# Neighborhood attention in a three-block kernel: when Q and K are turned, how far apart the steps of a task lie, and which engine scales the exponentials

## What was changed

Five things. (1) Q is turned after chunk 2 and K after half of chunk 4, all into banks Y to Y+3, and the four conversions that fall there come before or after the copies of K. (2) A task's turn comes three steps after its scores, its value product four, and the tasks have six buffers for the exponentials in place of three. (3) GpSimd, not VectorE, multiplies the exponentials by the reciprocals (`na_pool`). (4) The projection work between the steps is spread otherwise: six halves of a unit at steps 0, 1, 2, 3, 5, 6 and eight quarters at 10 to 17; chunk 5 leaves PSUM at step 8, not 5. (5) The wait for window values is split by pairs of windows, and the output parts are done one step later. The buffers are NEXW = 6; `turn_bank` is gone at its three users; the diff's parts that only hand the new functions on are left out. The core of it:

```diff
@@ -138,7 +138,7 @@
         win = aux[:, 4096:4608].rearrange("p (w k) -> p w k", w=4)
         vwin = aux[:, 4096:8192].rearrange("p (w c) -> p w c", w=4)
         qB = qo[:].rearrange("p (a w k) -> p a w k", a=8, w=4)
-        exw = ex[:, :, 0, :].rearrange("p b (q k) -> p b q k", q=2)
+        exw = ex[:].rearrange("p b c (q k) -> p (b c) q k", q=2)
         aTw = aT[:].rearrange("p b (d q) k -> p b d q k", d=2)[:, :, 0]
         gates = aux[:, 0:4096].rearrange("p (t c) -> p t c", t=NT)
         bgate = aux[:, 4096:6144]
@@ -207,7 +207,8 @@
         s_scr = sem("scratch_written")
         s_win = sem("window_mask_landed")
         s_ilv = sem("rpb_interleaved")
-        s_vw = sem("window_values_landed")
+        s_vw = [sem(f"window_values_landed{i}") for i in range(4)]
+        s_ri = sem("row_reciprocals")
         s_qtd = sem("qT_second_head_ready")
         s_qte = sem("qT_first_head_ready")
         s_nab = sem("bias_landed")
@@ -809,6 +810,19 @@
             if ii[-1] == 1:
                 last.then_inc(s_used, 1)
 
+        def part_quarter(pe, n0, r, u, at):
+
+
+            pe.wait_ge(s_lo, RING + n0 + u + 1)
+            j, s, i, t = u % 2, slot(n0 + u), at // 2, at % 2
+            pe.wait_ge(s_xl, XB[r] + 2 * j + i + 1)
+            k, c, o = 2 * j + i, slice(t * P, (t + 1) * P), ps[:, Y + 2 * t]
+            nc.tensor.matmul(o, xhi[:, k, c], whi[:, s, i], start=k == 0, stop=False)
+            nc.tensor.matmul(o, xhi[:, k, c], wlo[:, s, i], start=False, stop=False)
+            last = nc.tensor.matmul(o, xlo[:, k, c], whi[:, s, i], start=False, stop=False)
+            if at == 3:
+                last.then_inc(s_used, 1)
+
         def end_rows(pe, n0, r, nr):
 
             pe.wait_ge(s_xl, XB[r] + (5 if r == 6 else 4))
@@ -833,9 +848,6 @@
         def keys(kind, t):
 
             return t + 1 if kind == "b2" else NT
-
-        def turn_bank(kind, bk):
-            return (Z + 2, Z + 3, Y + 1, Y + 3)[bk] if kind == "na" else Y + bk
 
         def qk_turn(pe, m, kind, which):
 
@@ -848,7 +860,7 @@
                 for p in (2 * bk, 2 * bk + 1):
                     c0 = qk_cols(kind, p)[which]
                     for t in range(NT):
-                        o = ps[:, turn_bank(kind, bk), (p % 2) * S + t * P:(p % 2) * S + (t + 1) * P]
+                        o = ps[:, Y + bk, (p % 2) * S + t * P:(p % 2) * S + (t + 1) * P]
                         ins = nc.tensor.transpose(o, qkv[:, t, c0:c0 + P], ident)
                 ins.then_inc(s_qt, 1)
 
@@ -1109,7 +1121,7 @@
             for w in range(4):
                 for r in range(GR):
                     p0 = (r % 2) * GW + NW[w] // 4
-                    sp.dma_start(vwin[r::GR, w, c], qkv[p0:p0 + 32, r // 2, 2 * D + c.start:2 * D + c.stop]).then_inc(s_vw, 16)
+                    sp.dma_start(vwin[r::GR, w, c], qkv[p0:p0 + 32, r // 2, 2 * D + c.start:2 * D + c.stop]).then_inc(s_vw[2 * half + w // 2], 16)
 
         def na_pe(pe, between):
             b = NTASK
@@ -1138,14 +1150,14 @@
                 if i >= 2:
                     pe.wait_ge(s_ate, b + i - 1)
                 for q in range(2):
-                    ins = nc.tensor.transpose(ps[:, Y + 1 + 2 * (i % 2), q * P:(q + 1) * P], exw[:, i % NEX, q], ident)
+                    ins = nc.tensor.transpose(ps[:, Y + 1 + 2 * (i % 2), q * P:(q + 1) * P], exw[:, i % NEXW, q], ident)
                 ins.then_inc(s_at, 1)
 
             def pv(i):
                 p, t = TASKS[i]
                 pe.wait_ge(s_ate, b + i + 1)
-                if i in (0, 8):
-                    pe.wait_ge(s_vw, 16 * 16 * (i // 8 + 1))
+                if i % 8 < 2:
+                    pe.wait_ge(s_vw[i // 8 * 2 + i % 8], 16 * 8)
                 if t == 0 and p >= 2:
                     pe.wait_ge(s_xl, XB[6] + p - 1)
                 for q in range(2):
@@ -1154,14 +1166,14 @@
                                            start=True, stop=True)
                 ins.then_inc(s_pv, 1)
 
-            for i in range(NTASK + 3):
+            for i in range(NTASK + 4):
                 if i < NTASK:
                     scores(i)
                 between(i)
-                if 2 <= i < NTASK + 2:
-                    turn(i - 2)
-                if i >= 3:
-                    pv(i - 3)
+                if 3 <= i < NTASK + 3:
+                    turn(i - 3)
+                if i >= 4:
+                    pv(i - 4)
 
         def head_rows(hh, p):
             rows = slice(hh * HD, (hh + 1) * HD)
@@ -1186,12 +1198,19 @@
                 ins = nc.vector.tensor_tensor(token_rows(xlo, rows, p), o, token_rows(xhi, rows, p).bitcast(F32), ALU.subtract)
             ins.then_inc(s_xl, 1)
 
+        def na_pool(pool):
+            for i in range(NTASK):
+                p, t = TASKS[i]
+                pool.wait_ge(s_ri, i + 1)
+                nc.gpsimd.tensor_tensor(exw[:, i % NEXW], exw[:, i % NEXW],
+                                        ri[:, t, 2 * p:2 * p + 2].unsqueeze(2).broadcast_to([P, 2, P]), ALU.mult).then_inc(s_a, 1)
+
         def na_act(act, n0, between):
             b = NTASK
-            for i in range(NTASK + 2):
+            for i in range(NTASK + 3):
                 between(i)
-                if i >= 2:
-                    j = i - 2
+                if i >= 3:
+                    j = i - 3
                     act.wait_ge(s_at, b + j + 1)
                     if j >= 2:
                         act.wait_ge(s_pv, b + j - 1)
@@ -1200,10 +1219,10 @@
                     p, t = TASKS[i]
                     act.wait_ge(s_mx, b + i + 1)
                     for q in range(2):
-                        nc.scalar.activation(exw[:, i % NEX, q], exw[:, i % NEX, q], ACT.Exp, bias=nmx[:, i % 2, q:q + 1],
+                        nc.scalar.activation(exw[:, i % NEXW, q], exw[:, i % NEXW, q], ACT.Exp, bias=nmx[:, i % 2, q:q + 1],
                                              accum_out=rs[:, t, 2 * p + q:2 * p + q + 1]).then_inc(s_ex, 1)
-                if i >= 5 and i % 2 == 1:
-                    na_out_act(act, n0, (i - 5) // 2)
+                if i >= 6 and i % 2 == 0:
+                    na_out_act(act, n0, (i - 6) // 2)
             na_out_act(act, n0, 7)
 
         def na_dve(dve, steps, between):
@@ -1213,22 +1232,21 @@
                 if i < NTASK:
                     p, t = TASKS[i]
                     dve.wait_ge(s_sc, b + i + 1)
-                    if i >= NEX:
-                        dve.wait_ge(s_at, b + i - 2)
-                    steps.done(nc.vector.tensor_tensor(exw[:, i % NEX], ps[:, Z + i % 2, 0:2 * P].rearrange("p (q k) -> p q k", q=2),
+                    if i >= NEXW:
+                        dve.wait_ge(s_at, b + i - NEXW + 1)
+                    steps.done(nc.vector.tensor_tensor(exw[:, i % NEXW], ps[:, Z + i % 2, 0:2 * P].rearrange("p (q k) -> p q k", q=2),
                                                        nab[:, p, 2 * t:2 * t + 2], ALU.add))
                     if i >= 2:
                         dve.wait_ge(s_ex, 2 * (b + i - 1))
-                    nc.vector.tensor_reduce(nmx[:, i % 2], exw[:, i % NEX], AX_X, ALU.max, negate=True).then_inc(s_mx, 1)
+                    nc.vector.tensor_reduce(nmx[:, i % 2], exw[:, i % NEXW], AX_X, ALU.max, negate=True).then_inc(s_mx, 1)
                 if i >= 1:
                     j = i - 1
                     p, t = TASKS[j]
                     dve.wait_ge(s_ex, 2 * (b + j + 1))
-                    steps.done(nc.vector.reciprocal(ri[:, t, 2 * p:2 * p + 2], rs[:, t, 2 * p:2 * p + 2]))
-                    nc.vector.tensor_tensor(exw[:, j % NEX], exw[:, j % NEX],
-                                            ri[:, t, 2 * p:2 * p + 2].unsqueeze(2).broadcast_to([P, 2, P]), ALU.mult).then_inc(s_a, 1)
-                if i >= 6 and i % 2 == 0:
-                    na_out_dve(dve, (i - 6) // 2)
+                    nc.vector.reciprocal(ri[:, t, 2 * p:2 * p + 2], rs[:, t, 2 * p:2 * p + 2]).then_inc(s_ri, 1)
+                if i >= 7 and i % 2 == 1:
+                    na_out_dve(dve, (i - 7) // 2)
+            na_out_dve(dve, 5)
             between(NTASK + 1)
             na_out_dve(dve, 6)
             na_out_dve(dve, 7)
@@ -1471,6 +1489,7 @@
             pool.wait_ge(s_rx, 5)
             nc.gpsimd.memset(qB[0:HD, :, :, HD:P], 0.0).then_inc(s_kz, 1)
             nc.gpsimd.memset(qB[HD:P, :, :, 0:HD], 0.0).then_inc(s_kz, 1)
+            na_pool(pool)
             post_pool(pool, steps, 4, 1.0)
             pre_pool(pool, steps, 5)
             post_pool(pool, steps, 5, 0.5)
@@ -1514,25 +1533,33 @@
             ffn_act(act, 0, n["f0"], 0)
             post_act(act, 0, 1, n["f0"] + 65, 0.5, 1, gainA(0, 2), 1)
 
+            def na_qkv_act(n0, r):
+                for e in range(4):
+                    tops_act(act, n0 + UP * e)
+                    evac_act(act, 1, n0, e, r, IN_ORDER)
+                    if e == 2:
+                        na_q_act(act)
+                tops_act(act, n0 + UP * 4, range(2))
```

(98 more changed lines are left out.)

## What the kernel has to compute

```python
def _neighborhood_attention(h, w_in, w_out, rpb):
    q, k, v = jnp.split(h @ w_in, 3, axis=-1)
    # reshaped to (b, rows=4, GRID_W=64, heads=16, 64)
    ...
    col_start = jnp.clip(cols - kw // 2, 0, GRID_W - kw)          # kw = 16
    col_idx = col_start[:, None] + jnp.arange(kw)[None, :]
    def row_step(r):
        k_win, v_win = k_band[:, :, col_idx], v_band[:, :, col_idx]
        ...
        sc = jnp.einsum('bqhd,brqjhd->bhqrj', q_row, k_win).astype(jnp.float32) * scale
        sc = sc + bias.astype(jnp.float32)[None]
        p = jax.nn.softmax(sc.reshape(b, nh, GRID_W, kh * kw), axis=-1)
        return jnp.einsum('bhqrj,brqjhd->bqhd', p.reshape(sc.shape), v_win)
    ...
    return o @ w_out
```

## The kernel as it stood

| what | value |
|---|---|
| median of 3 runs | 1407.54 us (1406.1 to 1408.18) |
| the profiled execution, its own time | 1408.91 us |
| its span | 1407.1 us |
| granted TensorE clock, mean | 0.998 |
| TensorE busy | 1383.7 us (98%) |
| VectorE busy | 874.1 us (62%) |
| ScalarE busy | 752.5 us (53%) |
| GpSimd busy | 108.5 us (8%) |
| chain that ended last, TensorE's share | 94% |
| last chunks, turns and the 16 tasks | from about 757 to 809 us |

### Profiler output for the unedited kernel

How to read it: one execution, slowest core, us unless ns; L and a number is a source line. 1 busy time by engine, 2 the same in 40 slices (tenths; PEclk the granted TensorE clock), 3 DMA queues, 4 the chain that set the end, 5 groups by cost and what they waited for, 6 DMA issues and landing times.

```text
span 1407.1 us, 20415 instructions
## 1 busy us (share of the span) xinstructions
PE 1383.7 (98%) x6556; PEld 1146.2 (81%) x6556; DVE 874.1 (62%) x1231; ACT 752.5 (53%) x1292; POOL 108.5 (8%) x168
## 2 busy tenths in 40 slices
PE   8999999999999999999999899999999999999998
PEld 6888888878888888888887788888888898888887
DVE  5555566777555566555566866555667876675564
ACT  6444455566444455444465764444555575565553
POOL 2322210011000000000010000000013000000000
PEclk9999999999999999999999999999999999999999
DMA  8866737315655647556565336556565523555551
GB/s 274 254 206 197 220 129 255 115 46 173 213 182 188 201 135 226 192 184 191 179 204 176 113 118 224 184 191 198 181 219 173 171 75 105 188 182 187 185 184 45
DMA packets 192565, 248.43 MB, mean 177 GB/s; under 512 B 17127, under 2 KB 130035, under 8 KB 192384
## 3 DMA queue, kind: packets, MB, share of 16 engines
q1 hardware_dynamic: 189472, 243.40, 54.6%
q0 software_dynamic: 2928, 4.31, 1.3%
q10 hardware_dynamic: 112, 0.05, 0.0%
HBM read 244.40 MB, written 1.18 MB: 175 GB/s over the span
## 4 chain that ended last, share of the span: by engine, by line
PE 94%; DVE 3%; ACT 2%; issue 1%; DMA 0%; ACTq 0%; DVEq 0%
PE ps L287 25%; PE ps L289 25%; PE ps L288 25%; PE ps L317 2%; PE ps L324 2%; PE ps L314 2%; PE ps L667 1%; PE ps L899 1%; PE ps L376 1%; PE ps L378 1%; PE ps L339 1%; PE ps L377 1%; ACT whi L272 1%; DVE wlo L280 1%; PE ps L935 1%
## 5 line engine op out<-in xcount | busy, mean ns | idle before, releaser
L280 DVE TENSOR_TENSOR wlo<-raw,whi 128x1024 fp32r<-128x1024 f32 x450 | 546.4, 1226 | 347.6 <-ACT whi L272 347.0
L272 ACT CAST whi<-raw 128x1024 fp32r<-128x1024 f32 x450 | 468.9, 1051 | 323.3 <-PE ps L289 312.9
L287 PE MATMUL ps<-whi,xhi 128*128 128x512 f32 x1196 | 471.2, 394 | 0.3 <-DVE xlo L480 0.3
L289 PE MATMUL ps<-whi,xlo 128*128 128x512 f32 x1196 | 466.7, 390 | 0.0
L288 PE MATMUL ps<-wlo,xhi 128*128 128x512 f32 x1196 | 466.7, 390 | 0.0
L289 PEld LDWEIGHTS ps<-whi,xlo 128*128 128x128 f32 x1196 | 225.2, 188 | 47.3
L287 PEld LDWEIGHTS ps<-whi,xhi 128*128 128x128 f32 x1196 | 225.5, 189 | 46.1 <-issue 0.5
L288 PEld LDWEIGHTS ps<-wlo,xhi 128*128 128x128 f32 x1196 | 225.4, 188 | 45.8
L287 PE MATMUL ps<-whi,thi 128*128 128x512 f32 x384 | 154.0, 401 | 0.0
L289 PE MATMUL ps<-whi,tlo 128*128 128x512 f32 x384 | 150.2, 391 | 0.0
L288 PE MATMUL ps<-wlo,thi 128*128 128x512 f32 x384 | 149.7, 390 | 0.0
(11 more groups left out here) (209 smaller groups left out, 1234.4 us busy)
## 6 DMA issues: line engine op xcount, KB each, us to landing
raw<-in_ffn_wg_dram SPq DMA_DIRECT2D x176, 256.0 KB, 2.9
raw<-in_ffn_wu_dram SPq DMA_DIRECT2D x176, 256.0 KB, 3.1
raw<-in_ffn_wd_dram SPq DMA_DIRECT2D x176, 256.0 KB, 3.0
raw<-in_w_ffn_up_dram SPq DMA_DIRECT2D x88, 256.0 KB, 3.7
raw<-in_w_in_dram SPq DMA_DIRECT2D x80, 256.0 KB, 3.3
raw<-in_diff_w_in_dram SPq DMA_DIRECT2D x48, 256.0 KB, 3.2
raw<-in_na_w_in_dram SPq DMA_DIRECT2D x48, 256.0 KB, 3.2
raw<-in_w_ffn_down_dram SPq DMA_DIRECT2D x44, 256.0 KB, 3.2
```

The source lines that it names most:

```text
L272: nc.scalar.copy(whi[:, s], raw[:, s]).then_inc(s_hi, 1)
L280: nc.vector.tensor_tensor(wlo[:, s], raw[:, s], whi[:, s].bitcast(F32), ALU.subtract).then_inc(s_lo, 1)
L287: nc.tensor.matmul(outs[t], ahi[:, c], whi[:, s, i], start=start, stop=False)
L289: last = nc.tensor.matmul(outs[t], alo[:, c], whi[:, s, i], start=False, stop=stop)
```

## Forecast, written ahead of the run

TensorE was taken to bound the whole kernel; 5.9 us of its idle time and 2.3 us of lowered clock made 8.2 us at stake, half kept as gain: 1407.5 - 4.2 = 1403.3 us, range 1400.3 to 1407.3.

## Measured

New time over old: 0.9984, so close to no change.

The changed kernel took 1406.84 us (median of 20 runs, 1404.98 to 1407.55) against 1409.38 us (20 runs, 1405.84 to 1412.87) for the one before: a ratio of 0.9984, 95% interval 0.9977 to 0.9990. By the ratio that is 2.3 us less (1.4 to 3.2), by the two medians 2.5, where 4.2 us were forecast. It lies in the range that was given, but within 0.2% of the kernel before, for which the forecast had a chance of 0.24 only. The profiled execution's span is 1405.0 us against 1407.1.

What follows compares the result with a forecast made beforehand.

Steps and rivals of the forecast that it cites:

- the size of the second wait: Second half's window-value transfers, started at step 8, needed at steps 12 and 13: 1 to 2 us of TensorE waiting.
- the case of a slower kernel: Second half's value transfers 5 us late, clock dips again, GpSimd's operations delay turns: near 1410 us; slower by over 0.2%, chance 0.10.
- K turned sooner: At 762 to 769 us, TensorE's 1.8 us wait for the last turned K and the dip behind it should go.
- GpSimd in VectorE's place: Neighborhood attention steps: VectorE loses 16 multiplies of 424 ns; one more step between scores and turn covers GpSimd's 744 ns.
- What was at stake: TensorE's 5.9 us idle and 2.3 us of lowered clock at 762-769, 781-787 and 805-811 us: 8.2 us, half kept as gain.

## Afterwards

### Why the gain was half of the forecast

**The main cause.** The changed kernel gains 2.3 us and not more because the gather of the window values, the operands of its value products, starts 4.3 and 3.5 us later than before for the two halves of the heads, while the products that need it come sooner (the one that needs the second half's last transfer could start at 794.96 us in place of 795.46). TensorE waits 1.65 and 2.90 us for gathered values, and behind the longer wait its granted clock is 0.72 in the mean of 6 us, which costs 6 x 0.28 = 1.7 us. With half of the gather left out the changed kernel was 5.4 us faster (1401.29 against 1406.71 us) and had neither the waits nor the low clock; with the whole gather, but chunk 5 (the second half's values) copied out of PSUM one step sooner, it was 3.5 us faster (1403.24 us). In the kernel before, leaving out half of the gather changed nothing (ratio 0.9998).

**The step that failed: the size of the second wait.** I put "1 to 2 us of waiting" at each half of the gather, with its 16 transfers issued 594 ns apart. The first wait was 1.65 us. The second was 2.90, and the clock behind it made it 4.6, about 3 us over my term; the forecast missed by 1.9 us (4.2 against 2.3). Two things were missed. The larger is the clock, 1.7 us: the dip behind a wait was put only into the case of a slower kernel, though the trace of before showed one behind its wait of 1.8 us (0.87 and 0.86 from 762 to 775 us). The other is the start. I counted from step 8, at which chunk 5 is copied out of PSUM, with steps of some 1.9 us. The scores of that step began at 782.70 us, but the first transfer was issued at 785.96, since ScalarE first did an output part, a unit's conversion, a copy and an exponential of step 7; that is 3.3 us late, of which longer steps (2.1 us each from there to the fourteenth scores) gave some back. With chunk 5 copied one step sooner the first transfer went out at 783.72, the wait was 0.7 us and the clock stayed up.

**K turned sooner: right.** I said that the wait of 1.8 us for the last turned K and the dip behind it would go. The wait is now 0.55 us and the clock 1.00 from 762 to 775 us. By the rows that is 1.3 us of idle time and 7 x 0.13 + 6 x 0.14 = 1.75 us of clock. No run did this part alone, so its share of the 6.9 us that the changed kernel gains with half of the gather left out stays an inference.

**GpSimd in VectorE's place: wrong as a source of gain.** I counted VectorE's 16 multiplies of 424 ns among what is relieved. Returned to VectorE, they cost nothing that shows beside intervals of 1 to 2 us: ratio 0.9987 with either engine, and with half of the gather left out 0.9951 (GpSimd) and 0.9953 (VectorE). TensorE's 3.2 us of waits for scaled exponentials vanished in both. I take it that the third step between scores and turn covers the chain, whichever engine scales; no run took that step back alone, so this is not shown. GpSimd took 613 ns in the median for one multiply, 1.4 times VectorE's 424, and that was covered too. The Trainium skill, GPSIMD Engine Reference, Engine selection, puts an elementwise operation with two inputs at about twice VectorE's time on GpSimd; this trace shows 1.4, which is less.

**What was at stake: undercounted.** I summed 8.2 us of idle time and lost clock from three stretches and kept half (4.1, taken as 4.2) without a reason in the rows. Over all windows from 755 to 811 us the kernel before idled 7.6 us, and the clock cost 3.1 us: 10.7. The changed kernel idles 7.7 us and loses 1.7 to the clock, 9.4. With half of the gather left out it idles 3.7 and loses none: 7.0 us less than before, against 6.9 measured. So what the stretch shows of the changed kernel's gain (1.3 of the 2.3 us measured) lies in the clock; its idle time only changed its cause. The other runs bear this out. Of 42 runs of the kernel before on the chip of the experiments, the five whose mean granted clock was 1.000 (rounded, so up to 0.7 us of lost clock can hide in it) took 1405.71 to 1405.83 us. The changed kernel's six runs at that clock, one of them on that chip, took 1404.98 to 1405.67 us, so next to no lost clock is left in either and the gain is under 1 us; with chunk 5 copied a step sooner they took 1402.97 to 1403.91, and with half of the gather left out 1400.36 to 1401.43.

**The way to a slower kernel: half of it happened.** It had the second half's transfers 5 us late, the clock dipping behind that wait, and GpSimd's operations holding the turns back. The transfers were 2.9 us late and the clock did dip, but TensorE never waited for GpSimd.

**Issue time.** SyncE takes 10.2 us to issue the sixteen transfers of a half, and each lands 2.1 us after its issue begins, so the last one lands 11.7 us after the first was begun. The Trainium skill, DMA: Bandwidth & Descriptors, section Issuing engines are not separate DMA queues, calls the sequencer's time to initiate a DMA usually small relative to the DMA itself. For this row of short transfers inside the chip the trace does not agree: one takes 0.59 us to issue of its 2.1 us, and for the row as a whole the issue is 10.2 of the 11.7 us.

### What to carry to other kernels

When steps of a pipeline are moved closer to their inputs, list every transfer that had slack in the old order, with the time it lands and the time it is first needed: here the slack of the second half was about 1.3 us, and a start 3.5 us later, for a product that came 0.5 us sooner, made it a wait of 2.9. Find the start in the trace of the engine that must act first, which may be busy with other work, and not by the number of the step. Price a TensorE wait of 2 to 3 us with the low clock that may follow it; here that was more than half as much again. And before work goes to another engine, see whether a longer distance between the steps covers it already.

### What was not expected of the hardware

- The issue of a transfer within SBUF costs SyncE 594 ns (median), so that 16 transfers of 64 KB take 10.2 us to issue, where one lands 2.1 us after its issue begins.
- A wait's length alone did not tell whether the clock falls. In the changed kernel it stayed at 1.00 behind the wait of 1.65 us and was 0.72 in the window of 6 us behind the one of 2.90; in a second profile of the same kernel it was 0.86 over 12 us there (793 to 805 us), the same 1.7 us. In the kernel before it fell behind a wait of 1.8 us, and to 0.77 from 805 to 811 us, where the longest wait was 1.0 and the idle time 1.4 us.
- The kernel before, unchanged, ran at mean granted clocks from 0.995 to 1.000, and its time went with them: 1411.10 to 1411.47 us in three runs at 0.995, 1405.71 to 1405.83 us in five at 1.000. So the same schedule lost clock in some runs and next to none in others, by more than the whole gain of this change.
